# Second layer's modulation product accumulated on VectorE and folded by TensorE with a column of ones

## The diff under test

The first MLP's modulation product takes another form. The 512 KB loads are cut as two of the 8 row chunks by 512 output columns instead of all 8 chunks by 128 columns. For each such piece (48 in all, 12 in a block) VectorE multiplies the two row chunks by their scalars from `cT`, for both vectors, and accumulates them in `aacc` (128 partitions x 2 x 512). After every fourth piece TensorE sums `aacc` over the partitions: 8 matmuls with a 128x128 part of `aacc` as weights and a column of ones. The folds stand behind slots 5, 9 and 13 of a block; `aacc` is one buffer, and the first piece of a new sum waits for the fold of the one before. `ones` and `cT` are as before.

```diff
--- before.py
+++ after.py
@@ -154,6 +154,9 @@
 
         zin = at("zin", [P, HEADS, TOK], where=region_q + 16 * 4 * SLOT)
 
+        adap = [at(f"adap{i}", [P, 2, 512], where=nc_off[f"adaw{i}"]) for i in range(2)]
+        aacc = at("aacc", [P, 2, 512], where=region_q + 61440)
+        assert region_q + 61440 + 4096 <= 229344
         hidh = at("hidh", [P, KC, TOK], F32R, where=region_q)
         hidl = at("hidl", [P, KC, TOK], F32R, where=region_q + 24576)
         mtmp = at("mtmp", [P, 2, TOK], where=region_q + 49152)
@@ -190,6 +193,7 @@
         s_ada = [sem(f"s_ada{i}") for i in range(2)]
         hi_done, lo_done, proj_done, drained = sem("hi_done"), sem("lo_done"), sem("proj_done"), sem("drained")
         ada_done = sem("ada_done")
+        aw_used, aw_sum, aw_ps = sem("aw_used"), sem("aw_sum"), sem("aw_ps")
         xin_t = sem("xin_t")
         vec_t, vec_ready, c_ready = sem("vec_t"), sem("vec_ready"), sem("c_ready")
         mod_ready = sem("mod_ready")
@@ -332,6 +336,14 @@
                 if j == 1:
                     sp.dma_start(zin[:, :, :], zdram.rearrange("h p n -> p h n")).then_inc(s_zin, 16)
 
+            def load_columns(piece, slot, cols, kk):
+
+                if isinstance(piece, int) and piece < 2:
+                    sp.wait_ge(ada_done, 48 - 1 + piece)
+                else:
+                    sp.wait_ge(aw_used, 4 * piece - 4)
+                sp.dma_start(adap[slot][:, :, :], kview(A["ada_w"][1])[:, 2 * kk:2 * kk + 2, ds(cols * 512, 512)]).then_inc(s_ada[slot], 16)
+
             def mlp_loads(layer, blk, g0):
 
                 w1, w2 = kview(A["mlp_w1"][layer]), kview(A["mlp_w2"][layer])
@@ -343,10 +355,10 @@
                     load_w(g0 + 8 * blk + j, j % 2, src)
                     if layer == 0 and j < 6:
                         for v in range(2):
-                            tile = 12 * blk + 2 * j + v
-                            load_ada(1, tile, v, tile, free=48 + tile - 1)
-
-            with sp.Fori(0, 4) as blk:
+                            load_columns(12 * blk + 2 * j + v, v, 3 * blk + j // 2, 2 * (j % 2) + v)
+
+            mlp_loads(0, 0, S_MLP0 // 2)
+            with sp.Fori(1, 4) as blk:
                 mlp_loads(0, blk, S_MLP0 // 2)
             w_qkv, g0 = kview(A["da_w_qkv"][0]), S_QKV // 2
 
@@ -1001,6 +1013,23 @@
                 residual(S_DNOUT + u, u, u, 0, 2, GROUPS)
             norm(1)
 
+            def columns(blk, u):
+
+                piece, kk = 12 * blk + u, u % 4
+                dve.wait_ge(s_ada[u % 2], 96 * blk + 16 * (25 + u // 2))
+                if kk == 0 and not (isinstance(blk, int) and blk == 0 and u == 0):
+                    dve.wait_ge(aw_ps, 3 * blk + u // 4)
+                for i in range(2):
+                    k = 2 * kk + i
+                    for v in range(2):
+                        if k == 0:
+                            dve.tensor_scalar(aacc[:, v, :], adap[u % 2][:, i, :], cT[:, k, v:v + 1], None, ALU.mult).then_inc(aw_used, 1)
+                        else:
+                            dve.wait_ge(aw_used, 4 * piece + 2 * i + v - 1)
+                            ins = dve.scalar_tensor_tensor(aacc[:, v, :], adap[u % 2][:, i, :], cT[:, k, v:v + 1], aacc[:, v, :],
+                                                           op0=ALU.mult, op1=ALU.add)
+                            ins.then_inc(aw_used, 1)
+
             def mlp(layer, blk, last=False):
                 groups = norm_tokens[1 + 2 * layer]
                 t0 = groups[-1][0].start
@@ -1020,11 +1049,14 @@
                         dve.tensor_tensor(hidl[:, u, t0:TOK], msq[:, u % 2, t0:TOK], hidh[:, u, t0:TOK], ALU.subtract).then_inc(hid_lo, 1)
                     else:
                         residual(s, u - 8, u, layer, 5, groups)
+                    if layer == 0 and u < 12:
+                        columns(blk, u)
 
             mlp(0, 0)
             with dve.Fori(1, 4) as blk:
                 mlp(0, blk)
-            take_mods(1, 0, 48, 7, 0, 96)
+            dve.wait_ge(aw_ps, 12)
+            dve.tensor_tensor(mods[:, 1, :, :], pb[7][:, 0:96].rearrange("p (c v) -> p c v", v=2), bc(vecT[:, 0, 48:96], 2), ALU.add).then_inc(mod_ready, 1)
             take_wmod(2, 3)
             take_wmod(3, 3)
             norm(2)
@@ -1317,6 +1349,14 @@
                 matmul3(u, hh, hl, GROUPS, S_DNOUT + u, None if u else y_lo, 0)
             norm(1)
 
+            def fold(blk, i):
+
+                pe.wait_ge(aw_used, 48 * blk + 16 * i + 16)
+                for j in range(4):
+                    for v in range(2):
+                        ins = pe.matmul(pb[7][:, ds(24 * blk + 8 * i + 2 * j + v, 1)], aacc[:, v, j * P:(j + 1) * P], ones[:, 0:1], start=True, stop=True)
+                ins.then_inc(aw_ps, 1)
+
             def mlp(layer, blk):
                 groups = norm_tokens[1 + 2 * layer]
                 base = (S_MLP0, S_MLP1)[layer]
@@ -1330,9 +1370,8 @@
                         matmul3(u, hidh, hidl, groups, s, hid_lo, 32 * layer + 8 * blk)
                     else:
                         matmul3(u, hidh, hidl, groups, s)
-                    if layer == 0 and u < 12:
-                        tile = 12 * blk + u
-                        ada(48 + tile, u % 2, 96 * blk + 16 * (25 + u // 2), 7, tile)
+                    if layer == 0 and u in (5, 9, 13):
+                        fold(blk, (u - 5) // 4)
 
             with pe.Fori(0, 4) as blk:
                 mlp(0, blk)
```

## The program it belongs to

```python
def modulate(x, w, shift, scale):
    return rms_norm(x, w) * (1 + scale) + shift

def squared_relu_mlp(h, w1, w2):
    a = jax.nn.relu(h @ w1)
    return (a * a) @ w2
...
def reference(x, c, ctx, c_ctx, ada_w, ada_b, norm_w, mlp_w1, mlp_w2, ...):
    xc = ctx
    silu_c = jax.nn.silu(c)
    silu_cc = jax.nn.silu(c_ctx)
    for i in range(DEPTH):
        last = i == DEPTH - 1
        m_lat = jnp.split((silu_c @ ada_w[i] + ada_b[i])[:, None, :], 6, axis=-1)
        m_ctx = jnp.split(silu_cc @ ada_w[i] + ada_b[i], 6, axis=-1)
        h_lat = modulate(x, norm_w[i, 0], m_lat[0], m_lat[1])
        h_ctx = modulate(xc, norm_w[i, 0], m_ctx[0], m_ctx[1])
...
        x = x + m_lat[2] * y_lat
        x = x + m_lat[5] * squared_relu_mlp(modulate(x, norm_w[i, 1], m_lat[3], m_lat[4]), mlp_w1[i], mlp_w2[i])
        if not last:
            xc = xc + m_ctx[2] * y_ctx
            xc = xc + m_ctx[5] * squared_relu_mlp(modulate(xc, norm_w[i, 1], m_ctx[3], m_ctx[4]),
                                                  mlp_w1[i], mlp_w2[i])
    return rms_norm(x, final_norm)
```

## Where the time went without the edit

| | before |
|---|---|
| time, median of 3 | 3002.33 us (3000.45 to 3005.75) |
| span of the profiled execution | 2999.1 us |
| PE busy | 2640.2 us (88%) |
| PEld busy | 2215.5 us (74%) |
| DVE busy | 1280.0 us (43%) |
| ACT busy | 892.8 us (30%) |

### One profiled run, no edit

The page is one execution under the profiler, slowest core; times in us unless marked ns, Lnnn a source line. Parts: engine busy times, 40 slices in busy tenths (PEclk is TensorE's granted clock), DMA queues, the critical chain, the costliest instruction groups (busy, mean ns, idle before and its releaser), DMA issues. The chain is left out here.

```text
span 2999.1 us, 37863 instructions
## 1 busy us (share of the span) xinstructions
PE 2640.2 (88%) x14953; PEld 2215.5 (74%) x14953; DVE 1280.0 (43%) x2101; ACT 892.8 (30%) x1453; POOL 127.8 (4%) x124
## 2 busy tenths in 40 slices
PE   7799996999999996989999999979955555899998
PEld 7688895888888894768888888858722322688886
DVE  0255523676766663432232222243153444444443
ACT  1232222322223316242121212165223233433322
POOL 0000002221121110000000000000000000000000
PEclk6599998999999997899999999979988888999999
DMA  6023341000000010213232323212100000133321
GB/s 184 22 85 97 106 126 47 1 1 2 1 2 1 1 71 1 71 36 117 73 92 85 113 85 106 71 54 67 57 0 0 0 0 0 56 99 98 98 94 60
DMA packets 209301, 170.96 MB, mean 57 GB/s; under 512 B 4857, under 2 KB 205963, under 8 KB 209163
## 3 DMA queue, kind: packets, MB, share of 16 engines
q1 hardware_dynamic: 208523, 165.85, 17.7%
q0 software_dynamic: 640, 3.15, 0.4%
HBM read 163.73 MB, written 5.24 MB: 56 GB/s over the span
## 5 line engine op out<-in xcount | busy, mean ns | idle before, releaser
L1129 PE MATMUL bank<-hh,whi 128*128 128x512 f32 (+1 forms) x1792 | 533.4, 362 | 67.3 <-DVE hl L763 30.0
L1129 PE MATMUL bank<-hh,wlo 128*128 128x512 f32 (+1 forms) x1792 | 522.8, 356 | 0.0
L1129 PE MATMUL bank<-hl,whi 128*128 128x512 f32 (+1 forms) x1792 | 522.5, 356 | 0.0
L1129 PEld LDWEIGHTS bank<-hh,whi 128*128 128x128 f32 x1792 | 294.4, 192 | 132.4 <-issue 52.3
L451 ACT ACTIVATE whi<-raw 128x1024 fp32r<-128x1024 f32 x200 | 211.0, 1055 | 464.7 <-PE bank L1129 464.1
L1129 PEld LDWEIGHTS bank<-hh,wlo 128*128 128x128 f32 x1792 | 295.4, 192 | 48.8
L1129 PEld LDWEIGHTS bank<-hl,whi 128*128 128x128 f32 x1792 | 295.2, 192 | 47.9
L744 DVE TENSOR_TENSOR wlo<-raw,whi 128x1024 fp32r<-128x1024 f32 x200 | 244.7, 1223 | 125.8 <-ACT whi L451 125.3
L996 DVE SCALAR_TENSOR_TENSOR xT<-bank,mods,xT 128x512 f32<-128x512 f32 x120 | 75.8, 659 | 389.4 <-PE bank L1129 389.4
L1129 PE MATMUL bank<-hidh,wlo 128*128 128x512 f32 (+1 forms) x768 | 233.6, 358 | 0.0
L1129 PE MATMUL bank<-hidh,whi 128*128 128x512 f32 (+1 forms) x768 | 233.1, 358 | 0.0
(11 more groups left out here) (212 smaller groups left out, 3246.5 us busy)
## 6 DMA issues: line engine op xcount, KB each, us to landing
raw<-in_mlp_w SPq DMA_DIRECT2D x64, 1024.0 KB, 5.4
adaw<-in_ada_w SPq DMA_DIRECT2D x96, 512.0 KB, 4.0
raw<-in_dn_w_in SPq DMA_DIRECT2D x16, 1024.0 KB, 6.5
raw<-in_da_w_qkv SPq DMA_DIRECT2D x12, 1024.0 KB, 5.1
raw<-in_dn_w_out SPq DMA_DIRECT2D x4, 1024.0 KB, 5.0
raw<-in_da_w_out SPq DMA_DIRECT2D x4, 1024.0 KB, 4.9
z_scratch<-zst POOLq DMA_DIRECT2D x8, 384.0 KB, 3.1
zin<-z_scratch SPq DMA_DIRECT2D x1, 3072.0 KB, 16.2
```

What stands on the lines that cost most here:

```text
L1129: ins = pe.matmul(pb[2 * (u % 2) + i][:, 0:n], w[u % 2][:, k, :], x[:, k, cols], start=(k == 0 and j == 0), stop=(k == KC - 1 and j == 2))
```

## Measured

Faster: a run takes 0.92% less time than it did.

| | before | after |
|---|---|---|
| time, median | 3002.76 us of 4 (3000.45 to 3005.75) | 2975.11 us of 4 (2972.76 to 2978.78) |
| ratio to before, 95% interval | | 0.9908 (0.9896 to 0.9920) |
| span of the profiled execution | 2999.1 us | 2970.9 us |
| mean granted clock | 0.928 | 0.924 |

The kernel is 27.7 us faster, 0.9%. (One more run of the kernel before, taken beside the changed one, is in its median here.) Nearly all of it lies in the first MLP, whose slots run from 1304.9 to 1942.6 us in the kernel before. Two rows mark the ends of the stretch compared here: the last chunk of the MLP's first slot and the first sum of the norm behind the MLP. First the timeline of TensorE in the kernel before (start us, duration us, instruction, and in brackets the idle time ahead and its releaser).

A forecast was written before the change was run, and what follows sets the result against it. TensorE was taken to pace the first MLP. Tiles, folds and pauses summed to -86 + 21.5 + 32 = -33 us as written, with about 8 us for the clock and 2 us for loads besides; predicted 2978 us, range 2960 to 2998.

The forecast's parts named there:

- What sets the time: First MLP: TensorE sets the pace, busy 458 of 460 us, VectorE 126; each modulation tile takes 1.79 us of its slot.
- Tiles less folds: First MLP, TensorE: 48 tiles at 1.79 us removed, 86 us; 12 folds at about 1.8 us added, 21.5 us.
- The eight pauses: Pieces 4 and 8 wait for the fold, the next split behind them: TensorE waits about 4 us, eight times, 32 us.
- the hand-overs: Two or three within each pause, beside 2.2 us of piece and 1.23 us of split, making about 4 us.
- The slow clock: Granted clock can fall in the pauses; if half of the eight bring that, 2 to 3 us each, about 8 us more.
- Weight loads: Loads queue behind pieces that VectorE must free first; 2 us counted for that.
- The strongest way to the other side: Every pause drops the clock, late loads stall each block's first eight slots (32 x 1 us): about 3010 us; slower 0.07.

The follow-up runs named there:

- the kernel with short pauses: Changed kernel with the split put in the middle of pieces 4 and 8, between first and accumulating products: 2970.28 us, ratio 0.9903 to the kernel before.

## Review

### Why the prediction was right

The forecast was 2978 us and the measured time 2975.11 us. The mechanism stands up term by term; that the number came so near is partly luck, since misses of 2 to 6 us in four terms partly cancel, to 3.6 us in all.

**What sets the time.** The claim was that TensorE paces the first MLP and that the 48 modulation tiles stand on its path. It held. With seven eighths of the tiles' products left out of the kernel before, and its loads kept, the kernel took 2925.48 us against 3001.82, 76.3 us less, where tiles fully on the path at 1.79 us each would give 75.

**Tiles less folds.** The forecast had 86 us removed and 21.5 us added, 64.5 net. With the pauses gone (three accumulators instead of one) the stretch from the first slot's end to the next norm takes 557.66 us, against 625.16 us before the change: 67.5 us net, 3.0 more than forecast. The forecast read 1.79 us as the gap between a tile's first weight load and the projection's next one, and that price was right. VectorE splits one weight tile for each slot, and these splits of the kernel before show the price: with a modulation tile between them they stand 10.26 us apart, without one 8.48.

```profile
1562.30 1.23 DVE L744 TENSOR_TENSOR wlo<-raw,whi 128x1024 fp32r<-128x1024 f32 x1
1572.56 1.23 DVE L744 TENSOR_TENSOR wlo<-raw,whi 128x1024 fp32r<-128x1024 f32 x1
...
1926.74 1.23 DVE L744 TENSOR_TENSOR wlo<-raw,whi 128x1024 fp32r<-128x1024 f32 x1
1935.22 1.23 DVE L744 TENSOR_TENSOR wlo<-raw,whi 128x1024 fp32r<-128x1024 f32 x1
```

The 48 tiles less 12 folds are 36 x 1.79 = 64.4 us. The other 3 us are no part of the tiles: the kernel before had 1.6 us of short pauses without a named releaser and about 1.6 us of reduced clock in this stretch, which none of the other profiled kernels has. Why they are gone is open; one execution of each kernel was profiled. Over the whole profiled execution three accumulators saved 64.8 us (2999.1 to 2934.3), so the 3 us do not show in the total.

**The eight pauses.** VectorE may start pieces 4 and 8 of the 12 in a block, which overwrite the accumulator, only when TensorE's fold behind the next slot has read it, and the split for the slot after that stood behind these pieces. The forecast gave about 4 us each, 32 us; the trace shows 3.43 to 3.50 us each, 27.6 us. VectorE's part was as forecast (2.12 us of piece, 1.22 us of split), and the hand-overs took far less than assumed, about 0.2 us together. The cause is shown twice: three accumulators gave 2935.39 us, and one accumulator with the split moved ahead of the piece gave 2933.00 us. In the second, VectorE still waited 26.9 us for the folds, and TensorE's pauses were gone. The Trainium skill, "TensorE: Matmul & The Clock Gate", section "Architectural detail: the array is 16× 32×32, not 1× 128×128", says that VectorE takes its instructions strictly first in, first out. The trace agrees: at 1366.78 us the split starts only behind the piece that had waited 7.33 us, though its input had been ready since 1360.05.

**The slow clock.** This term was right in kind and wrong in its parts. The forecast had half of the eight pauses drop the clock, at 2 to 3 us each, 8 us in all. All eight did, and they cost 13.8 us together, 1.7 us each: the changed kernel's stretch of 599.01 us, less 557.66 us without pauses, less 27.6 us of pauses. Behind the first pause the granted clock was 0.50, 1.2 GHz, from 1368 to 1372 us and 1.00, 2.4 GHz, again from 1374 us. The same page of the Trainium skill, section "What's actually happening" in its Part 1, says that this clock gate knows just these two rates. The trace agrees: the two-microsecond windows behind the pause show 0.50, one mixed 0.57, and 1.00.

**Weight loads.** The 2 us set aside for loads queued behind pieces were not needed. ScalarE waited 122.1 us for them in the changed kernel, and TensorE not at all.

**The sum.** Forecast in the first MLP: -86 + 21.5 + 32 + 8 + 2 = -22.5 us. From 3002.33 us that gives 2980 us; the forecast's 2978 is 2 us lower without a reason given. Measured there: -67.5 + 27.6 + 13.8 = -26.1 us, of a total of -27.7 us. Against the forecast the tiles less folds gave 3.0 us more, the pauses cost 4.4 less, the loads 2 less and the clock 5.8 more. The other 1.6 us lie outside the stretch and are no more than the scatter of single executions, 3000.45 to 3005.75 us before the change. The strongest way to the other side, 3010 us, had every pause drop the clock and late loads stall 32 further slots by 1 us each. Its terms add up to more than it says: 2980 us with 32 for the slots and about 8 for the other four pauses are near 3020. The clock's part of it came about, the loads' part in none of these runs.

**Main cause of the measured outcome.** TensorE does 36 fewer groups of eight small products (64.4 us, with the two small losses of the kernel before 67.5), and 41.4 us of that is given back in the eight pauses and the slow clock behind them, because the wait for the single accumulator stands on VectorE ahead of the split that TensorE's next slot needs.

What stays open: why the two-microsecond pauses cost as much slow clock as those of 3.5 us, and why single executions of the kernel with short pauses fall near 2965 and near 2976 us. Only one execution of it was profiled. Whether the small products of the fold just ahead of a pause help the clock to fall was not tried either. By themselves they did not: with three accumulators the clock was 1.00 through all twelve folds.

### What to carry to other kernels

When work moves from the pacing engine to an idle one, list what stands behind each new wait in that engine's order: a wait that is harmless by itself becomes a pause of the pacing engine if the next operand's preparation is queued behind it. Moving that preparation ahead, or three accumulators instead of one, was worth 40 us here, more than the change itself (27.7 us). Price a pause of TensorE with the slow stretch behind it (here 3.45 us of pause cost 5.2 us), and take the price of a removed piece from slot to slot (1.79 us here). If a stretch then loses more than that price times the count, look in the old trace for pauses and slow windows that were there beside it, before giving the difference to the piece.

### What the runs showed of the hardware that was not expected

Pauses of 2.11 to 2.18 us, 39 us and more apart in an otherwise busy TensorE, had a reduced clock behind all eight of them (a mean of 0.50 to 0.73 over six microseconds), for 15.9 us of loss; pauses of 3.43 to 3.50 us cost 13.8 us. In the one profiled execution of each kernel, pauses shortened by 40% saved nothing of the clock's price. The fall can also come after work has resumed: behind one 2.11 us pause, the seventh, the first pair of products still took 0.62 us, and the six microseconds that followed had a mean clock of 0.72.

VectorE's product without accumulation took 482 ns for 512 f32 columns (0.94 ns a column), the accumulating one 744 ns (1.45 ns a column).
